# The grouped product from fp32r halves, and eight two-token tiles by matmuls of 512 columns

**Profiler page.** How to read it: one execution, slowest core, us unless ns; L and a number is a source line. 1 busy time by engine, 2 the same in 40 slices (tenths; PEclk the granted TensorE clock), 3 DMA queues, 4 the chain that set the end, 5 groups by cost and what they waited for, 6 DMA issues and landing times.

```text
span 1114.3 us, 15668 instructions
## 1 busy us (share of the span) xinstructions
PE 1006.4 (90%) x6420; PEld 904.5 (81%) x6420; DVE 708.3 (64%) x1114; ACT 448.2 (40%) x656; POOL 42.6 (4%) x84
## 2 busy tenths in 40 slices
PE   5889999999877989989898888995997988999996
PEld 3158888787646879988897888995987978999996
DVE  1455779561596268998755789546538677566543
ACT  3271111604583155422643326546332353444441
POOL 0000010020000000010000220000000000000000
PEclk9969999999988989999998998997988989999999
DMA  9613677694313545787460883532424555655561
GB/s 373 262 38 95 226 267 261 208 356 154 94 57 95 151 128 179 270 289 264 134 178 30 314 310 94 152 98 84 123 65 127 176 166 168 187 177 185 190 203 61
DMA packets 52921, 194.71 MB, mean 175 GB/s; under 512 B 6001, under 2 KB 7153, under 8 KB 51442
## 3 DMA queue, kind: packets, MB, share of 16 engines
q1 hardware_dynamic: 41330, 151.76, 42.0%
q0 software_dynamic: 11520, 41.95, 10.7%
HBM read 192.64 MB, written 1.05 MB: 174 GB/s over the span
## 4 chain that ended last, share of the span: by engine, by line
PE 69%; DVE 14%; ACT 7%; DMA 5%; issue 4%; SPq 0%; DVEq 0%; POOL 0%; ACTq 0%; POOLq 0%
PE ps L478 13%; PE ps L466 13%; PE ps L479 13%; PE ps L480 13%; PE ps L544 5%; DMA modw<-in_mod_w 3%; DVE w_lo L1137 3%; PE px L442 3%; PE ps L429 2%; ACT w_hi L813 2%; PE px L526 2%; DVE modw L1171 1%; DMA raw<-in_stream 1%; DVE c_row L1464 1%; PE ps L585 1%
## 5 line engine op out<-in xcount | busy, mean ns | idle before, releaser
L1137 DVE TENSOR_TENSOR w_lo<-raw,w_hi 128x1024 fp32r<-128x1024 f32 x184 | 222.8, 1223 | 159.9 <-ACT w_hi L813 159.7
L813 ACT ACTIVATE w_hi<-raw 128x1024 fp32r<-128x1024 f32 x184 | 193.4, 1055 | 131.7 <-DMA raw<-in_stream 131.3
L478 PE MATMUL ps<-h_hi,w_hi 128*128 128x256 f32 (+1 forms) x672 | 205.7, 306 | 26.1 <-DVE h_lo L1162 9.4
L479 PE MATMUL ps<-h_lo,w_hi 128*128 128x256 f32 (+1 forms) x672 | 201.4, 300 | 0.0
L480 PE MATMUL ps<-h_hi,w_lo 128*128 128x256 f32 (+1 forms) x672 | 201.4, 300 | 0.0
L478 PEld LDWEIGHTS ps<-h_hi,w_hi 128*128 128x128 f32 x672 | 131.9, 196 | 37.0 <-DVE w_lo L1137 16.8
L480 PEld LDWEIGHTS ps<-h_hi,w_lo 128*128 128x128 f32 x672 | 132.3, 197 | 3.1
L479 PEld LDWEIGHTS ps<-h_lo,w_hi 128*128 128x128 f32 x672 | 132.6, 197 | 2.4
L478 PE MATMUL ps<-h2o_hi,w_hi 128*128 128x256 f32 x352 | 108.6, 309 | 28.4 <-ACT og L1047 12.0
L466 PE MATMUL ps<-h,raw 128*128 128x256 f32 x512 | 111.2, 379 | 0.0
L466 PEld LDWEIGHTS ps<-h,raw 128*128 128x128 f32 x512 | 97.3, 190 | 14.1 <-issue 1.0
(11 more groups left out here) (292 smaller groups left out, 1806.6 us busy)
## 6 DMA issues: line engine op xcount, KB each, us to landing
raw<-in_stream SPq DMA_DIRECT2D x260, 512.0 KB, 3.7
modw<-in_mod_w POOLq DMA_DIRECT2D x80, 512.0 KB, 6.4
m<-in_mod_w SPq DMA_DIRECT2D x8, 1024.0 KB, 17.4
c_row<-in_c_rows SPq DMA_DIRECT2D x3, 512.0 KB, 22.8
x<-in_xT SPq DMA_DIRECT2D x1, 1024.0 KB, 5.8
ctxT<-in_ctxT SPq DMA_DIRECT2D x1, 1024.0 KB, 7.9
ctx2T<-in_ctx2T SPq DMA_DIRECT2D x1, 1024.0 KB, 6.7
out_xT<-x SPq DMA_DIRECT2D x8, 128.0 KB, 2.0
```

Of the source, the lines that this page charges most:

```text
L478: pe.matmul(o, wh, hi, start=start, stop=False)
L479: pe.matmul(o, wh, lo, start=False, stop=False)
L813: act.activation(w_hi[split[0] % HI_RING][:], raw[n % RING][:], ACT.Copy).then_inc(w_hi_ready, 1)
L1137: v.tensor_tensor(w_lo[n % RING][:], raw[n % RING][:], w_hi[split[0] % HI_RING][:].bitcast(F32), ALU.subtract).then_inc(w_lo_ready, 1)
```

**Timings so far.**

- time, median of 3 runs: 1115.25 us (1110.71 to 1119.1)
- profiled execution: time, span: 1116.11 us, 1114.3 us
- mean granted TensorE clock: 0.949
- PE busy: 1006.4 us (90%)
- DVE busy: 708.3 us (64%)
- ACT busy: 448.2 us (40%)
- chain that ended last: PE 69%, DVE 14%, ACT 7%, DMA 5%, issue 4%
- grouped product (line 585): 502.3 to 529.7 us of the span

**Computes.**

```python
def odd_mixer(h, p, on_grid):
    z = h @ p["w_in"]
    u, g = jnp.split(z, [W_POOL], axis=-1)          # W_POOL = 2048
    d = multiscale_pool(u.reshape(bn * rows, GRID_W, W_POOL)).reshape(bn, n, W_POOL)
    d = d.reshape(bn, n, N_POOL_GROUPS, POOL_GROUP_DIM)     # 4 groups of 512
    y = jnp.einsum("bngi,gij->bngj", d, p["w_grp"]).reshape(bn, n, W_POOL) * p["scale"]
    return (y * jax.nn.silu(g)) @ p["w_out"]
...
hc = modulate_2(rmsnorm_2(ctx, g_mix[l]), mc[0], mc[1])
pc = hc @ w_in[l][:, :CTX_STATE_COLS]               # f (1024 columns) and i (512)
```

**Change tried.** The grouped weights join the split ones. d is rounded by ScalarE into d_hi and its remainder d_lo is made by VectorE, both in the og stage; each grouped product is then three fp32r matmuls. d_in moves to another place in the on-chip memory. The halves of the second block's normalised tokens lie side by side, and f 4-7 and i 0-3 take both token sets in one matmul of 512 columns.

```diff
--- before.py
+++ after.py
@@ -98,7 +98,7 @@
 PLACE = psum_groups()
 
 
-SPLIT_NAMES = ("xb", "ou", "og", "oa", "ob", "f", "i", "q", "u", "v", "o", "ga2", "gb2", "pa", "pb", "wo", "ua", "ub",
+SPLIT_NAMES = ("xb", "ou", "og", "grp", "oa", "ob", "f", "i", "q", "u", "v", "o", "ga2", "gb2", "pa", "pb", "wo", "ua", "ub",
                "d0", "d1", "d2")
 HALVED = [n for n, key in enumerate(ORDER) if key[0] in SPLIT_NAMES]
 NTH = {n: i for i, n in enumerate(HALVED)}
@@ -220,7 +220,9 @@
         ROWS = T // GRID_W
         opad = at("opad", W + 16, [16, ROWS, PW])
         og = at("og", W + 36, [16, T])
-        d_in = at("d_in", W + 52, [16, T])
+        d_hi = at("d_hi", W + 52, [16, T], F32R)
+        d_lo = [at(f"d_lo{g}", W + 16 + 5 * g, [4, T], F32R) for g in range(4)]
+        d_in = at("d_in", W + 78, [16, T])
         win = [at("win0", W + 68, [16, PW]), at("win1", W + 73, [16, PW])]
         y_hi = at("y_hi", W + 78, [16, T], F32R)
         vr1 = at("vr1", W + 94, [T])
@@ -235,15 +237,15 @@
         sq2 = at("sq2", W + 24, [KT, T])
         vr = at("vr", W + 32, [4, T])
         t2 = at("t2", W + 68, [KT, T])
-        h2o_hi = at("h2o_hi", W + 36, [KT, T], F32R)
-        h2o_lo = at("h2o_lo", W + 44, [KT, T], F32R)
-        h2c_hi = at("h2c_hi", W + 52, [KT, T], F32R)
-        h2c_lo = at("h2c_lo", W + 60, [KT, T], F32R)
+        h2_hi = at("h2_hi", W + 36, [2, KT, T], F32R)
+        h2_lo = at("h2_lo", W + 52, [2, KT, T], F32R)
+        h2o_hi, h2c_hi = h2_hi[:, 0], h2_hi[:, 1]
+        h2o_lo, h2c_lo = h2_lo[:, 0], h2_lo[:, 1]
         Lg = at("Lg", W, [2, HEADS, 2, T])
         Kk = at("Kk", W + 16, [2, HEADS, 2, T])
         kdT = at("kdT", W + 32, [HEADS, 2, P])
-        u2 = at("u2", W + 52, [HEADS, T])
-        v2 = at("v2", W + 56, [HEADS, T])
+        u2 = at("u2", W + 44, [HEADS, T])
+        v2 = at("v2", W + 48, [HEADS, T])
         St = at("St", W + 60, [CHUNKS, HEADS, P])
         tq = at("tq", W + 68, [HEADS, T])
         qi = at("qi", W + 72, [HEADS, T])
@@ -305,6 +307,7 @@
         cv_ready = sem("cv_ready")
         conv_done = sem("conv_done")
         ya_ready, yb_ready = sem("ya_ready"), sem("yb_ready")
+        d_raw, d_round = sem("d_raw"), sem("d_round")
         d_ready, oa_ready, ob_ready, m_ready = sem("d_ready"), sem("oa_ready"), sem("ob_ready"), sem("m_ready")
         cc_ready = sem("cc_ready")
         crow_ready = sem("crow_ready")
@@ -578,12 +581,14 @@
                 thirds("og", t, *h1)
 
             for t in range(KT):
-                w, o = weights("grp", t), bank_of("grp", t)
-                pe.wait_ge(d_ready, t // 2 + 1)
+                wh, wl = split_weights("grp", t)
+                o = bank_of("grp", t)
+                g = t // 2
+                pe.wait_ge(d_ready, g + 1)
                 for e in range(2):
                     for k in range(4):
-                        mm = pe.matmul(o[:, e * T:(e + 1) * T], w[:, 4 * e + k, :], d_in[:, 4 * (t // 2) + k, :],
-                                       start=(k == 0), stop=(k == 3))
+                        mm = three(o[:, e * T:(e + 1) * T], wh[:, 4 * e + k, :], wl[:, 4 * e + k, :], d_hi[:, 4 * g + k, :],
+                                   d_lo[g][:, k, :], k == 0, k == 3)
                 mm.then_inc(tile_done, 1)
             stats(px[1], lambda k: sqc[:, k, :], 3 * KT)
             for t0_ in range(0, KT, 4):
@@ -617,11 +622,8 @@
 
                 wh, wl = split_weights(name, t)
                 o = bank_of(name, t)
-                for s in range(2):
-                    hi, lo = both[s]
-                    for k in range(KT):
-                        mm = three(o[:, s * T:(s + 1) * T], wh[:, k, :], wl[:, k, :], hi[:, k, :], lo[:, k, :], k == 0,
-                                   k == KT - 1)
+                for k in range(KT):
+                    mm = three(o[:, :], wh[:, k, :], wl[:, k, :], h2_hi[:, :, k, :], h2_lo[:, :, k, :], k == 0, k == KT - 1)
                 mm.then_inc(tile_done, 1)
 
             for t in range(4, 2 * HEADS):
@@ -974,6 +976,9 @@
                    .then_inc(free_of("ou", t), 1)
             for t in range(2 * KT):
                 done("og", t)
+                for g in {3: (0, 1), 5: (2,), 8: (3,)}.get(t, ()):
+                    act.wait_ge(d_raw, g + 1)
+                    act.activation(d_hi[:, 4 * g:4 * g + 4, :], d_in[:, 4 * g:4 * g + 4, :], ACT.Copy).then_inc(d_round, 1)
                 act.activation(og[:, t, :], psum_of("og", t)[:, 0:T], ACT.Silu).then_inc(free_of("og", t), 1)
             for t in range(KT):
                 done("grp", t)
@@ -1479,11 +1484,16 @@
                 dg = d_in[:, 4 * g:4 * g + 4, :].rearrange("p a (r c) -> p (a r) c", c=GRID_W)
                 S.do(tt_(dg, mean, inv, ALU.mult))
                 S.sync()
-                v.tensor_tensor(dg, dg, inner(g), ALU.subtract).then_inc(d_ready, 1)
+                v.tensor_tensor(dg, dg, inner(g), ALU.subtract).then_inc(d_raw, 1)
             for g in range(8, 12):
                 for s in range(MOD_SLOTS):
                     t = g * MOD_SLOTS + s
                     ahead("og", t - 8 * MOD_SLOTS)
+                    for n in {6: (0, 1), 9: (2,), 12: (3,)}.get(t - 8 * MOD_SLOTS, ()):
+                        v.wait_ge(d_round, n + 1)
+                        part = slice(4 * n, 4 * n + 4)
+                        v.tensor_tensor(d_lo[n][:], d_in[:, part, :], d_hi[:, part, :].bitcast(F32), ALU.subtract) \
+                         .then_inc(d_ready, 1)
                     emptied(v, "og", t - 8 * MOD_SLOTS)
                     second_mods(g, s, 2, mod_c, t - 4 * KT, False)
                     second_mods(g, s, 0, mod, t, True)
```

**After the run.** The edit cost 1.2% of the run time.

The kernel takes 1129.88 us, median of 4 runs (1127.95 to 1131.09), against 1114.31 us (1110.71 to 1119.1) for the kernel before in the same comparison: a ratio of 1.0123, with a 95% interval of 1.0094 to 1.0151. It is slower, by 1.2% or some 14 us; the ratio is an estimate over the runs and not the quotient of the two medians, which differ by 15.6 us. The profiled executions took 1130.36 and 1116.11 us.

What follows compares the result with a forecast made beforehand. The prediction took VectorE, which makes low halves and remainders, to bound the grouped stage. Its sum was 1115.25 + 8.8 (VectorE's backlog) + 3 (slower clock) - 2 (wide tiles) = 1125 us, range 1113 to 1132.

Steps and rivals of the forecast that it cites:

- VectorE's backlog: Grouped stage: twelve added VectorE operations, 14.7 us, exceed its idle time of 0.9 plus about 5.0; 8.8 us on the path.
- TensorE's own gain: Grouped product: three fp32r matmuls per set take 2.9 us a tile instead of about 3.5; some 5 us for TensorE alone.
- The clock after the idle stretch: Statistics after the grouped product: TensorE idles several microseconds before them and its clock is lower; 3 us slower.
- The wide tiles: Two-token tiles: 512-column matmuls save 0.6 us a tile, 5 us over eight; most becomes waiting for low halves, 2 us remain.
- The strongest way to the other side: VectorE's backlog misses the grouped stage's end; TensorE sets the pace in both places, gaining 5 and up to 5 us: 1106 us.

**Why the prediction was right, and where it was off.**

The prediction was 1125 us with a range of 1113 to 1132, and slower by over 1% was held a little likelier than no change. The kernel took 1129.88 us against 1114.31, a ratio of 1.0123. The direction, the stage and the engine were right. Two of the three terms were mis-sized, both to the same side, and that the sum still came within 5 us is in part luck: 16.1 us in the stage and 3.0 in the statistics, in place of 8.8, 3 and -2, would have made 19.1, and some 5 us of that did not reach the end, for reasons the prediction didn't name.

**Main cause.** The grouped product from halves gives VectorE twelve more operations of 128x1024, and VectorE, not TensorE, sets the end of that stage. With the grouped product changed alone the kernel took 1130.63 us, ratio 1.0135; with the wide tiles alone 1116.59, ratio 1.000. In the trace the last gated output of the grouped product comes 16.1 us later, counted from VectorE's first low half behind the window sums of the og stage, while TensorE finished its share at 535 us and idled until 548.

**VectorE's backlog: 8.8 us forecast, 16.1 measured.** The forecast took twelve operations of 1.22 us, 14.7 us, and let 5.9 us of VectorE's idle time absorb part. The first half was nearly right: operations start 1.14 us apart, which makes 13.7 us, and leaving out the four remainders of d gave 4.4 us back, with intervals that overlap a little (4.2 us in the trace). That the eight low halves cost the same each is the sum of their start times and wasn't tested alone. The second half failed. Only 1.4 of those 5.9 us were free room, 0.9 us of waiting for TensorE's product and 0.5 for a weight tile to arrive, and they were filled. The other 4.5 were waits inside a round trip: gated output on VectorE, its rounding on ScalarE, the next weight tile's rounding behind it, that tile's low half on VectorE, and then the next gated output, 3.71 us in all. A later start of VectorE moves such a wait and doesn't fill it. And since the grouped weights are now split as well, the loop has seven such turns instead of four, and its waits grew from 4.5 to 8.3 us. So the added work is 13.7 us, the waits add 3.8, and 1.4 were absorbed: 16.1. With ScalarE rounding one weight tile further ahead, and no work removed, a turn took 2.5 us and the kernel 1122.32, ratio 1.0057: 7.4 of the 14 us went with the round trip. Part of the waits that went had been in the kernel before too; there they should have cost little, by the trace, since TensorE's grouped matmuls ended only 1.7 us before the last gated output began. TensorE's own gain, forecast at 5 us, was 3.2 (24.8 us busy instead of 28) and was worth nothing, as foreseen.

**The clock after the idle stretch: 3 us forecast.** In the profiled execution the statistics took 6.7 us instead of 3.7, at a granted clock of 0.50, its lower level of 1.2 GHz, after 13 us without work. But it isn't all the change's doing. In the kernel that has the wide tiles alone, the same as the old one up to this place, with TensorE idle for only 3.1 us, the statistics took 6.7 us too, and seven extra matmuls ahead of the statistics made the old kernel 0.2% faster (0.9981, 0.9966 to 0.9996). The Trainium skill ("TensorE: Matmul & The Clock Gate", Part 1: The HAM clock gate) calls the number of slow matmuls run-variable, the same kernel showing 6, 11 or 14 at its start. These traces agree: the first statistics of the kernel, the same 16 matmul records, took 6.1 us in the trace before the change, 5.7 after it and 6.6 with the wide tiles alone. How much of the 14 us the clock makes isn't settled: filling the idle stretch of the changed kernel gave 1.6 us, with intervals that overlap, left the clock at 0.64 as the statistics began, and its statistics took 5.4 us, as long as in two kernels that idled 12.7 us unfilled (5.5 with the grouped product changed alone, 5.4 without the remainders of d). So the lower clock cost 1.7 to 3.0 us in the statistics of the traces with the long idle stretch, and the forecast's 3 us, read off another stretch at clock 0.64, came out at the upper end.

**The wide tiles: 2 us of gain forecast, none measured.** The prediction put what a wide matmul saves at 0.6 us a tile, 5 us in all, and let most of it turn into waiting. The 0.6 had no row behind it. The trace shows a wide matmul every 0.227 us and two narrow ones every 0.240, so 0.3 us a tile, 2.5 us in all, and TensorE's wait for low halves there rose from 11.7 to 14.3 us. That part was the forecast's own mechanism, and by the traces it took everything; the interval of that run (0.9978 to 1.0021) leaves room for 2 us either way. The Trainium skill (the same page, "Wait — 56ns, not 53.3ns?") puts the time between starts at columns over 2.4 GHz plus a small fixed cost, so that joining two matmuls saves one such cost. By that rule it would be an estimated 109 and 216 ns; this case measured 120 and 227, the same shape with a larger cost, and the measured values decide.

**The strongest way to the other side** in the prediction was that VectorE's backlog wouldn't reach the end of the stage, and 1106 us. It failed on the first count: VectorE's last gated output began 11 us after TensorE's last grouped matmul.

**What stays open.** The stage's 16.1 us and the slow statistics' 3.0 make 19.1, less 1.6 us that the profiled execution was ahead when og began. The two traces end only 14.3 us apart. The 3.2 us that come back between the statistics ahead of the second block's first projection and the end come back in the kernel without wide tiles as well (3.6), so they aren't theirs. VectorE's wait for modulation weights to arrive in that stretch fell from 11.7 us to 9.5, and to 8.7 without wide tiles: a later stage finds more of them there. That would fit most of it, but it wasn't tested. In part of that stretch, too, 690 to 695 us, the old kernel's execution ran at 0.50 clock; whether that accounts for them wasn't tried.

**What to carry to other kernels.**

Before you count an engine's idle time as room for added work, look at what it waits for. If the wait ends with work that itself starts from this engine's last result, it is a round trip, and it stays however late the engine runs; if it ends with another engine's own earlier work or with a transfer, added work can fill it, as it did for 1.4 of the 5.9 us here. Splitting a product into halves moves its price from the matmul engine to the engines that make the halves, so it pays only where those have room; here TensorE's 3 us less work cost 14. When a stage has become bound by such a loop, move the other engine's unrelated work one step ahead before you take work away.

**What was unexpected in the hardware.**

TensorE's clock at one and the same place was at full or at half in different executions of the same instructions up to it: 16 matmul records of statistics took 3.72 us after 3.6 us without work, at a granted clock of 1.00, and 6.69 after 3.1, at 0.50. After 12.7 us without work they took 6.73, 5.51 and 5.43 in three kernels. A single profile can't say what such a stretch costs. And VectorE's operations on 128x1024 elements show bars of 1.22 us but start 1.14 us apart; a sum of many is better made from start times.
